# A two-block transformer kernel: the branch products of the second block in three rounded passes instead of one float32 product

## The diff under test

The branch weights are split like all others, one 128-column tile at a time. The heads' results are stored as a rounded high part (ScalarE) and a low part (VectorE, new stage `head_low`), in the second half of `h_hi` and `h_lo` and in `mix`. Tile 7, which branches b and c share, exists twice, with zeros in the rows of the other branch; eight small VectorE operations write the zeros once, before the first layer of the second block. Each output tile then has 9 tiles of 128 rows times three passes. Branches b and c are multiplied first, then a.

```diff
         for c in range(4):
-            chunk(("branch", layer), 0, KT, r(c * 2 * P, 2 * P), [(("branch", layer, c), 0, KT, 0, 2 * P)], False)
+            pair(("branch", layer), r(c * 2 * P, 2 * P), [("branch", layer, 2 * c), ("branch", layer, 2 * c + 1)])
...
-    w.beside.append(pipeline("head_scores", "head_mix", "head_turn", items, last_of))
+
+    def heads():
+        kept = []
+        for stages in pipeline("head_scores", "head_mix", "head_turn", items, last_of):
+            yield kept + stages
+            kept = [("head_low", *s[1:]) for s in stages if s[0] == "head_values"]
+        yield kept
+    w.beside.append(heads())
...
-    for c in range(4):
-        w.order += [("product", GI["branch", layer, c], 0)] + [("branch_out", layer, c - 1, 1)] * (c > 0)
-        w.order += [("product", GI["branch", layer, c], 1), ("branch_out", layer, c, 0)]
-    w.after.append(iter([[("branch_out", layer, 3, 1)]]))
+    for j in range(KT):
+        w.order += [("product", GI["branch", layer, j], 0), ("product", GI["branch", layer, j], 1)]
+        w.order += [("branch_out", layer, j - 1)] * (j > 0)
+    w.after.append(iter([[("branch_out", layer, KT - 1)]]))
...
+    def results(self, branch, tile):
+        if tile == KT - 1:
+            n = 0 if branch == "b" else 2
+            return self.mix_r[:, n, 0:T], self.mix_r[:, n + 1, 0:T]
+        return self.h_hi_r[:, tile, T:2 * T], self.h_lo_r[:, tile, T:2 * T]
...
-BRANCH_ROWS = (((0, 0, P), (1, 0, P), (2, 0, P)), ((3, 0, P), (4, 0, P), (7, 0, 64)), ((5, 0, P), (6, 0, P), (7, 64, P)))
+LAST_HEAD = [max(n for n, head in enumerate(HEADS) if head[0] == branch) for branch in "abc"]
+BRANCH_TILES = ((0, 1, 2), (3, 4, 7), (5, 6, 7))
...
     def branch(gi, part):
         grp = GROUPS[gi]
-        layer, c = grp.key[1:3]
-        w, _ = m.weights(grp)
-        q.wait_ge(*at("landed", grp.chunk))
-        q.wait_ge(*at("heads", layer, len(HEADS) - 1))
-        for b, rows in enumerate(BRANCH_ROWS):
-            bank = bank_for("branch", layer, 2 * c + part, b, small=part)
-            for n, (k, r0, r1) in enumerate(rows):
-                i = mm(bank[:, 0:T], w[r0:r1, k, part * P:(part + 1) * P], m.mix[r0:r1, k, 0:T], start=n == 0, stop=n == 2)
-            i.then_inc(*products.inc("branch_sums", layer, 2 * c + part, b))
+        layer, j = grp.key[1:3]
+        _, lo = m.weights(grp)
+        hi = m.high(grp)
+        q.wait_ge(*at("lo", grp.split))
+        for b in ((1, 2), (0,))[part]:
+            bank = bank_for("branch", layer, j, b, small=j % 2)
+            q.wait_ge(*at("head_low", layer, LAST_HEAD[b]))
+            q.wait_ge(*at("zeros"))
+            for n, k in enumerate(BRANCH_TILES[b]):
+                z_hi, z_lo = m.results("abc"[b], k)
+                mm(bank[:, 0:T], hi[:, k, :], z_hi, start=n == 0, stop=False)
+                mm(bank[:, 0:T], hi[:, k, :], z_lo, start=False, stop=False)
+                i = mm(bank[:, 0:T], lo[:, k, :], z_hi, start=False, stop=n == 2)
+            i.then_inc(*products.inc("branch_sums", layer, j, b))
+        if part == 1:
+            prog.events[("group", gi)] = prog.events[("branch_sums", layer, j, 0)]
...
     def head_values(layer, n):
-        _, _, tile, p0, _ = HEADS[n]
+        branch, _, tile, p0, _ = HEADS[n]
         q.wait_ge(*at("head_values", layer, n))
-        act(m.mix[p0:p0 + HD, tile, 0:T], m.banks.of("head_values", layer, n)[p0:p0 + HD, 0:T], ACT.Copy).then_inc(
-            *made.inc("drained", "head_values", layer, n))
-        prog.events[("heads", layer, n)] = prog.events[("drained", "head_values", layer, n)]
+        if n == 0:
+            q.wait_ge(*at("zeros"))
+        act(m.results(branch, tile)[0][p0:p0 + HD], m.banks.of("head_values", layer, n)[p0:p0 + HD, 0:T], ACT.Copy).then_inc(
+            *made.inc("head_high", layer, n))
...
     def rel_mask(layer):
         q.wait_ge(*at("rel", layer))
+        if layer == DEPTH:
+            q.wait_ge(*at("group", GI["out", 1, KT - 1]))
+            for n in range(8):
+                rows, half = slice(HD, P) if n < 4 else slice(0, HD), slice(n % 2 * P, (n % 2 + 1) * P)
+                i = ts(m.mix_r[rows, n // 2, half], m.c("ones", P)[rows], 0.0, None, ALU.mult)
+            i.then_inc(*made.inc("zeros"))
         v.memset(m.rel[0:64, :, T - 64:T], MASKED).then_inc(*made.inc("rel_masked", layer))
...
+    def head_low(layer, n):
+        branch, _, tile, p0, _ = HEADS[n]
+        rows = slice(p0, p0 + HD)
+        hi, lo = m.results(branch, tile)
+        q.wait_ge(*at("head_high", layer, n))
+        tt(lo[rows], m.banks.of("head_values", layer, n)[rows, 0:T], hi[rows].bitcast(F32), ALU.subtract).then_inc(*made.inc("drained", "head_values", layer, n))
+        prog.events[("head_low", layer, n)] = prog.events[("drained", "head_values", layer, n)]
+
-    def branch_out(layer, c, i):
-        j = 2 * c + i
+    def branch_out(layer, j):
         parts = [m.half[3 * (j % 2) + b] for b in range(3)]
         if j >= 2:
             q.wait_ge(*at("y_high", layer, j - 2))
-        for b in range(3):
+        for b in (1, 2, 0):
             q.wait_ge(*at("branch_sums", layer, j, b))
-            q.wait_ge(*at("gates", layer, c))
+            q.wait_ge(*at("gates", layer, j // 2))
             tt(parts[b], m.banks.of("branch", layer, j, b)[:, 0:T], m.gates[:, b * KT + j, :], ALU.mult).then_inc(
                 *made.inc("drained", "branch", layer, j, b))
-        for b in (1, 2):
-            own()
-            tt(parts[0], parts[0], parts[b], ALU.add).then_inc(*made.inc(*(["y", layer, j] if b == 2 else [])))
+        own()
+        tt(parts[1], parts[1], parts[2], ALU.add).then_inc(*made.inc())
+        own()
+        tt(parts[0], parts[0], parts[1], ALU.add).then_inc(*made.inc("y", layer, j))
         q.wait_ge(*at("y_high", layer, j))
         tt(m.h_lo_r[:, j, 0:T], parts[0], m.h_hi_r[:, j, 0:T].bitcast(F32), ALU.subtract).then_inc(
             *made.inc("y_low", layer, j))
```

More of the change, by code:

```diff
@@ L100, in weights_plan, with chunk @@
     chunks, groups = [], []
-    splits = [0]
-    def chunk(matrix, k0, nk, cols, parts, split=True):
+    def chunk(matrix, k0, nk, cols, parts):
         chunks.append((matrix, k0, nk, cols))
         for key, kf, n, coff, ncol in parts:
-            groups.append(Group(key, len(chunks) - 1, kf, n, len(cols), coff, ncol, k0 + kf,
-                                splits[0] if split else -1))
-            splits[0] += split
+            groups.append(Group(key, len(chunks) - 1, kf, n, len(cols), coff, ncol, k0 + kf, len(groups)))
     def pair(matrix, cols, keys):
@@ L795, in finished @@
 def finished(gi):
-    grp = GROUPS[gi]
-    if grp.key[0] == "branch":
-        return "branch_sums", grp.key[1], 2 * grp.key[2] + 1, 2
     return "group", gi
@@ L1951, in vector_program @@
                   values_out=values_out, forget=forget, forget_cols=forget_cols, idx_add=idx_add, topk=topk,
-                  select=select, head_scores=head_scores, head_mix=head_mix, branch_out=branch_out)
+                  select=select, head_scores=head_scores, head_mix=head_mix, head_low=head_low, branch_out=branch_out)
     walk(order, stages)
```

## The program it belongs to

```python
def hybrid_mixer(h, cos, sin, w_in, b_in, rel_bias, w_branch, w_out):
    proj = h @ w_in + b_in
    ...
    o_a = dsa_attention(qa, ka, va, qi, ki, wi)                 # B, S, 384
    o_b = chunk_band_attention(...)                             # B, S, 320
    o_c = forgetting_attention(..., f_c)                        # B, S, 320
    gates = jax.nn.sigmoid(gate_logits.reshape(B, S, N_BRANCH, D))
    y = (gates[:, :, 0] * (o_a @ w_branch[:WIDTH_A])
         + gates[:, :, 1] * (o_b @ w_branch[WIDTH_A:WIDTH_A + WIDTH_B])
         + gates[:, :, 2] * (o_c @ w_branch[WIDTH_A + WIDTH_B:]))
    return y @ w_out

def second_block(x, c, ...):
    for l in range(DEPTH):
        ...
        x = x + g1 * hybrid_mixer(h, ...)
        x = x + g2 * swiglu(h, w_ffn_in[l], w_ffn_out[l])
    return rmsnorm(x, final_g)
```

## The kernel as it stood

| what | value |
|---|---|
| time, median of 3 runs | 2135.04 us (2127.92 to 2136.43) |
| the profiled execution's own time / its span | 2133.36 us / 2131.8 us |
| granted TensorE clock, mean over the span | 0.954 |
| TensorE (PE) busy | 1969.1 us, 92% |
| VectorE (DVE) / ScalarE (ACT) busy | 1525.4 us, 72% / 911.4 us, 43% |
| chain that ended last, by engine | PE 72%, DVE 21%, ACT 3% |
| float32 branch products, L942 | 288 records, 74.6 us busy, 3% of the chain |
| low part of a weight tile on VectorE, L1485 | 490 times, mean 1126 ns |

### One profiled run, no edit

The page is one execution under the profiler, slowest core; times in us unless marked ns, Lnnn a source line. Parts: engine busy times, 40 slices in busy tenths (PEclk is TensorE's granted clock), DMA queues, the critical chain, the costliest instruction groups (busy, mean ns, idle before and its releaser), DMA issues.

```text
span 2131.8 us, 30651 instructions
## 1 busy us (share of the span) xinstructions
PE 1969.1 (92%) x12320; PEld 1729.2 (81%) x12320; DVE 1525.4 (72%) x2732; ACT 911.4 (43%) x1528; POOL 285.8 (13%) x342
## 2 busy tenths in 40 slices
PE   6988778999999899679998999999999999999998
PEld 6775466788888787579998888879999888879998
DVE  6898979978777879788866477475456477566555
ACT  2424532432333244535545446525444446535443
POOL 2110001222222111002200110001210110001210
PEclk9998778999999989789999999999999999999999
DMA  8332224447766634257755332344555342344443
GB/s 345 109 129 79 80 89 178 176 167 273 271 227 234 237 108 150 99 183 267 267 182 187 123 130 99 129 142 170 193 177 179 121 148 100 123 145 158 179 168 129
DMA packets 70493, 354.28 MB, mean 166 GB/s; under 512 B 7504, under 2 KB 11984, under 8 KB 48080
## 3 DMA queue, kind: packets, MB, share of 16 engines
q1 hardware_dynamic: 44864, 259.51, 34.2%
q0 software_dynamic: 25488, 92.81, 12.5%
HBM read 351.24 MB, written 1.05 MB: 165 GB/s over the span
## 4 chain that ended last, share of the span: by engine, by line
PE 72%; DVE 21%; ACT 3%; issue 2%; DMA 1%; SPq 1%; DVEq 0%; ACTq 0%
PE psum L882 19%; PE psum L884 18%; PE psum L883 18%; DVE sb_mod_scratch L1514 6%; PE psum L942 3%; PE psum L926 3%; DVE r_ring L1485 3%; DVE sb_tmp L1615 2%; DVE sb_tmp L1560 1%; PE psum L1096 1%; PE psum L1113 1%; DVE r_h_lo L1550 1%; DVE sb_cols L1717 1%; DMA sb_modring<-w_modT 1%; PE psum L1087 1%
## 5 line engine op out<-in xcount | busy, mean ns | idle before, releaser
L882 PE MATMUL psum<-r_h_hi,sb_hi 128*128 128x256 f32 (+1 forms) x2512 | 788.9, 314 | 12.0 <-DVE r_ring L1485 11.8
L1136 ACT ACTIVATE sb_hi<-sb_ring 128x1024 fp32r<-128x1024 f32 (+3 forms) x490 | 477.8, 977 | 691.4 <-PE psum L884 626.1
L884 PE MATMUL psum<-r_h_hi,r_ring 128*128 128x256 f32 (+1 forms) x2512 | 770.2, 307 | 0.0
L1485 DVE TENSOR_TENSOR r_ring<-sb_ring,sb_hi 128x1024 fp32r<-128x1024 f32 (+3 forms) x490 | 550.5, 1126 | 260.2 <-ACT sb_hi L1136 259.8
L883 PE MATMUL psum<-r_h_lo,sb_hi 128*128 128x256 f32 (+1 forms) x2384 | 726.5, 305 | 0.0
L882 PEld LDWEIGHTS psum<-r_h_hi,sb_hi 128*128 128x128 f32 x2512 | 477.9, 190 | 70.4 <-issue 23.1
L884 PEld LDWEIGHTS psum<-r_h_hi,r_ring 128*128 128x128 f32 x2512 | 477.7, 190 | 24.4
L883 PEld LDWEIGHTS psum<-r_h_lo,sb_hi 128*128 128x128 f32 x2384 | 453.6, 190 | 21.1
L882 PE MATMUL psum<-r_arena,sb_hi 128*128 128x256 f32 (+1 forms) x704 | 217.9, 309 | 0.0
L883 PE MATMUL psum<-r_arena,sb_hi 128*128 128x256 f32 (+1 forms) x704 | 217.9, 309 | 0.0
L884 PE MATMUL psum<-r_arena,r_ring 128*128 128x256 f32 (+1 forms) x704 | 217.8, 309 | 0.0
(11 more groups left out here) (252 smaller groups left out, 2316.3 us busy)
## 6 DMA issues: line engine op xcount, KB each, us to landing
sb_ring<-w_stream SPq DMA_DIRECT2D x174, 1024.0 KB, 4.8
sb_mix<-w_modT POOLq DMA_DIRECT2D x96, 512.0 KB, 4.7
sb_ring<-w_stream SPq DMA_DIRECT2D x64, 704.0 KB, 4.1
sb_modring<-w_modT POOLq DMA_DIRECT2D x80, 512.0 KB, 3.9
sb_arena<-w_mod SPq DMA_DIRECT2D x8, 512.0 KB, 11.5
sb_ring<-w_stream SPq DMA_DIRECT2D x4, 912.0 KB, 4.4
sb_ring<-w_stream SPq DMA_DIRECT2D x6, 512.0 KB, 3.7
sb_ring<-w_stream SPq DMA_DIRECT2D x4, 768.0 KB, 4.2
```

Source lines behind the costliest of these rows:

```text
L882: mm(m.now[:, 0:n], hi[:, k, :], z_hi, start=begin, stop=False)
L884: i = mm(m.now[:, 0:n], lo[:, k, :], z_hi, start=False, stop=end)
L1136: act(m.high(grp), m.weights(grp)[0], ACT.Copy).then_inc(*highs.inc("hi", t))
L1485: tt(rounded, plain, m.high(grp).bitcast(F32), ALU.subtract).then_inc(*lows.inc("lo", t))
```

## Timing with the edit

Change in run time: +0.6%.

| | before | changed |
|---|---|---|
| time, median | 2133.39 us (8 runs, 2124.74 to 2136.43) | 2144.56 us (8 runs, 2139.29 to 2150.75) |
| ratio, 95% interval | | 1.006 [1.004, 1.0081] |
| the profiled execution's time / span | 2133.36 / 2131.8 us | 2149.23 / 2147.9 us |

The change made the kernel slower by about 0.6%; the forecast was 2138 us. A second comparison on another chip gave 1.0072 [1.0051, 1.0094], which agrees within the intervals.

What follows compares the result with a forecast made beforehand. TensorE bound the branch stage before; VectorE was expected to take back its gain. Twice 1.2 us for the output product, 0 to 1 us a layer for the heads and about 1 us for zeros led to 2138 us, range 2127 to 2152.

Steps and rivals of the forecast that it cites:

- the zeros: Zeros written before the second block's first layer: they cost about 1 us once.
- the two branch stages: Second block's two layers: the output product, awaiting the last low part, ends about 1.2 us later, twice 1.2 in all.
- VectorE would take back what TensorE gives: Branch stage: TensorE alone would give back 11.6 us a layer; VectorE's work was expected to take that back.
- it can't begin before the sigmoids and the third tile's high part are done: Branch stage start: sigmoids hold ScalarE until 1384.6, then a 1.0 us high part; VectorE waits until about 1385.7.
- about 3.95 us a tile: Branch stage: VectorE's 2.8 us per output tile plus one 1.13 us low-part subtraction, against 3.2 us of TensorE.
- my sum: VectorE's branch stage: from 1385.7, eight tiles (22.6 us) and eight subtractions (9.1 us) end near 1417.4; before, 1416.2.
- half clock: Branch stage, slow-side danger: TensorE with idle time might drop to half clock, a tile then needing 6.4 us.
- the heads' low parts: Heads: some 16 added operations of 0.43 us or less, VectorE busy 61 of 82 us; 0 to 1 us a layer.
- The faster side: Branch stage: subtractions fall into VectorE's waits, leaving TensorE's 25.5 us plus some 4 us stall; about 2120 us; faster by over 0.5%: 0.13.

Runs made afterwards that it cites:

- both: Changed kernel with the high part of weights ahead of that of `y` on ScalarE and most low parts of branch weights left out; 2131.44 us, ratio 1.0019.

## Review

### Why the forecast of "almost no change" held only roughly

I had forecast 2138 us, 3 us more than the 2135.04 us I knew, with 2127 to 2152 as the range; it is 2144.56 us against 2133.39, +0.6% [0.4%, 0.8%]. I had given a change within 0.5% a chance of 0.67 and a loss of more than 0.5% one of 0.20; the ratio falls into the second, and its interval reaches into the first. The direction of the sum was right, and its size was short by three terms; that the time lies in the range is owed to the width of the range. (My own terms, 2.4 us for the two branch stages, 0 to 2 for the heads and 1 for the zeros, add up to 3.4 to 5.4 us, so 3 was already a little low.)

- The main cause. Float32 products kept TensorE busy through the branch stage, 37.3 us for eight output tiles or 4.66 us a tile, and VectorE and ScalarE worked in its shadow. The rounded products do free TensorE (30.6 us busy instead of 37.3, and part of that at the lower clock). But each weight tile now needs a high part from ScalarE (its rounded copy) and a low part from VectorE (what the rounding left over), and the stage goes at the pace of a ring through these two engines: high part 1.05 us, low part 1.23, gate products 1.01, sums 0.88, high part of `y` 0.42; measured from one tile to the next it is 4.58 us. That is nearly TensorE's old pace, from a start that is 7.8 us later: VectorE's first gate product now stands behind four sigmoids of 1.5 us each, a high part of 1.0 us and two low parts of 2.4 us together, where it used to follow the first sigmoid. VectorE then takes 32.8 us instead of 35.6 from there to the last low part of `y`, so the stage ends 5.0 us later in each of two layers.

- Right: that VectorE would take back what TensorE gives, and that it can't begin before the sigmoids and the third tile's high part are done. Counted from the sigmoids' table load, I had VectorE's first operation of the stage at 8.4 us; it came at 8.3. With three of the four sigmoids moved behind the first high parts, the kernel took 2138.21 us instead of 2147.56 us on the same chip.

- Wrong: "about 3.95 us a tile", the time I gave VectorE for one output tile. I added VectorE's operations and took ScalarE's high parts of the weights as ready ahead of need. ScalarE works its list in order, and there the next high part stands behind the high part of `y`, which waits for VectorE's sums. With only this order changed, the period was 3.96 us and the stage ended 3.6 to 3.7 us earlier: the last low part of `y` was done 40.2 us after the table load, where my sum had 40.1; in the changed kernel it was 43.9. So the step that failed is this term, worth 0.62 us a tile. The trace agrees with the Trainium skill, "PSUM — Partial Sum Buffer", section "Engine vs sequencer instructions", by which the queues of ScalarE and VectorE are strictly first in, first out: ScalarE sat idle for 3.2 us a tile with that copy next in its list.

- Missing: the clock. I named half clock as a danger in the branch stage and left it out of the sum. It did fall there, for some 3 us behind the sigmoids, where the chain of work that ended last runs through ScalarE and VectorE. What shows as a cost came at the joint with the output product: TensorE ran 0.64 us out of 5 while the output product waited for the last low part of `y`, and then 5 us at 0.50, the lower of its two levels (1.2 instead of 2.4 GHz), with 23 products where 44 or 45 run at the higher. From that low part to the next norm it took 26.1 and 26.5 us instead of 23.7, so this joint costs 2.4 to 2.8 us a layer in that execution; in another execution the stretch took 24.7 and 25.5 us, 1.0 to 1.8 us more than before.

- Too small: the heads' low parts. I allowed 0 to 1 us a layer, because VectorE was busy for only 61 of 82 us there. They cost 1.55 us a layer, and in the trace all of it came back when they were left out. The average had hidden that VectorE has almost no slack in some of the heads. Before the change, its operations for one such head took 5.40 us with a single wait of 0.67 us among them, as long as TensorE's products for it; with a low part added they took 5.66 and 6.04 us. The zeros took 1.28 us of VectorE's time once, against the 1 us I had. Whether they lengthened the whole is not shown: the part of the first layer in which they stand, from the norm to the heads, was 0.6 us longer, and the same part of the second layer, which has no zeros, was 0.1 us longer in that execution and 1.0 us in another.

- The faster side that I named, about 2120 us if the subtractions fell into VectorE's waits, was not to be had. With seven eighths of the branch weights' low parts left out and ScalarE's order changed as well, the kernel was still at 1.0019 of the one before [1.0002, 1.0037]. From the sigmoids to the next norm it was 1.5 to 1.7 us a layer shorter than the kernel before, and the heads' low parts, 1.55 us a layer, took that back. TensorE then ran without a gap in the middle of the stage, but stood behind the sigmoids at its start and for VectorE's last tile at its end, each time with the lower clock after it.

Together, in the profiled executions, it is 7.4 and 7.7 us more from the sigmoids to the next norm and 1.55 us twice in the heads, 18.2 us. The part with the zeros was 0.6 us longer and the first block 0.5; the feed-forward part of one layer was 2.0 us shorter and the end behind the last norm 1.3 (7.3 us in all seven traces with the change, 8.6 before). That makes 16.0 us; the profiled execution was 16.1 us longer. The change touches neither the first block nor the feed-forward part; over the eight traces the first ended between 1143.8 and 1150.0 us, and the second took 192.9 to 196.4. So a single execution scatters by several us, for a reason that stays open.

By the medians the change costs 11 us in one comparison and 17 in the other; by the intervals it is 9 to 17 and 11 to 20 us, so the two agree. The same two terms, from the sigmoids to the next norm and in the heads, can be set beside the times of the other kernels, each against the kernel before on its chip:

| kernel | the two terms, from one trace, us | time, us |
|---|---|---|
| changed, second comparison | +15.9 | +17.3 |
| high part of weights ahead of that of `y` | +8.5 | +11.4 |
| most low parts of branch weights left out | +7.1 | +8.0 (a single execution) |
| both | -0.1 | +3.0 |
| heads' low parts left out | +13.7 | +16.6 (a single execution) |
| three sigmoids moved behind | +7.4 | +8.0 |

The times lie 0.6 to 3.1 us above the terms. The gain of the new order on ScalarE is therefore not contradicted by its time, but the time alone, with an interval of 9 to 19 us, does not show it.

### What to carry to other kernels

When a change takes work from the engine that sets the pace and gives small work to two others, add up not each engine's busy time but the loop: who hands to whom within one tile, in the order of each engine's list. If two in-order engines hand to each other twice a tile, the period can become the sum of all the steps in the loop, as the 4.58 us here. One entry moved in a list then took 0.62 us off each tile in the trace, where leaving out seven eighths of a subtraction took off 0.94. Look also at the start and the end of the shortened stage: the work that hid beneath the long one (here four sigmoids, and a last tile) comes into the open, and the idle time it makes can bring the clock down for the stage behind.

### What the runs showed of the hardware

- A float32 product of 128 by 128 by 256 took 516 ns in the stage (37.15 us for 72), a rounded one 117 to 119 ns: 4.4 times. The Trainium skill, "FP8 and Floating Point Precision", section "TensorE Precision Notes", says that true float32 goes through the array in four passes; the trace does not show the passes, only two records for each product and somewhat more than four times the cost of a rounded one.
- In the changed kernel the rounded products with the half-empty tiles, filled up with zeros, followed one another at the same 117 ns as those with full ones.
- The lower clock came after TensorE had stood idle for 3.8 us behind the sigmoids in the changed kernel, and for 2.9 us with the order changed and most low parts left out; the granted clock of the 5 us behind it was 0.66 and 0.69, and the first rounded products there followed one another at 213 ns instead of 117.
